# Retention stage: the pooled branch projected in front of the gate, its small products beside the gate's, heads turned ahead of the last bank

## What was changed

The weights of u are loaded and projected as the fourth block, and those of the gate as the fifth. The window products `po` lie behind the values in the middle of the gate's projection, and the group products `pw` in the middle of its second chunk, each two to a bank. ScalarE makes `yT` and `phi` ahead of the gate's evacuation; VectorE takes the moments and `plo` ahead of splitting the second chunk of the output weights. Banks are given by number. The heads' transposes lie ahead of the last bank of the second pooled chunk; the heads now use slots 4 to 7 and the pooled branch 8 to 11.

```diff
@@ -69,7 +69,7 @@
     plan += [("w_uq", 0, 3, 512 * j, 512) for j in range(3)]
     plan += [("w_ukv", 0, 2, 1024 * j, 1024) for j in range(2)]
     plan += rows("w_o", 4) + ffn("1")
-    plan += moving("ret_w_in", 0, 2560) + rows("mix_w_out", 4)[2:] + rows("mix_w_out", 4)[:2] + ffn("2")
+    plan += moving("ret_w_in", 0, 1536) + moving("ret_w_in", 2048, 512) + moving("ret_w_in", 1536, 512) + rows("mix_w_out", 4)[2:] + rows("mix_w_out", 4)[:2] + ffn("2")
     plan += stationary("pw1", 0, 2048)
     plan += rows("pw2", 4) + ffn("3")
     return plan
@@ -918,14 +918,14 @@
 
                 def scores():
                     for t in range(2):
-                        b = claim(f"rs{t}")
+                        b = claim(f"rs{t}", 6 + t)
                         e.wait_ge(*at("rkh1"))
                         for h in range(4):
                             sl = slice(128 * t, 128 * t + 128)
                             m = e.matmul(b[:, 128 * h:128 * h + 128], T.kT[:, h, sl], T.qT[:, h, sl], start=True,
                                          stop=True)
                         m.then_inc(*sig(key, f"rsm{t}"))
-                    b = claim("rst")
+                    b = claim("rst", 2)
                     e.wait_ge(*at("kd"))
                     e.wait_ge(*at("rv"))
                     for h in range(4):
@@ -935,58 +935,67 @@
 
                 def values():
                     for t in range(2):
-                        b = claim(f"bi{t}", keep=True)
+                        b = claim(f"bi{t}", 6 + t)
                         e.wait_ge(*at(f"Ms{t}"))
                         for h in range(4):
                             m = e.matmul(b[:, 128 * h:128 * h + 128], T.Ms[:, t, 128 * h:128 * h + 128],
                                          T.v[:, t, 128 * h:128 * h + 128], start=True, stop=True)
                         m.then_inc(*sig(key, f"bim{t}"))
-                    b = claim("cross", keep=True)
+                    b = claim("cross", 2)
                     e.wait_ge(*at("sta"))
                     for h in range(4):
                         m = e.matmul(b[:, 128 * h:128 * h + 128], T.qT[:, h, 128:256], T.sta[:, 128 * h:128 * h + 128],
                                      start=True, stop=True)
                     m.then_inc(*sig(key, "crossm"))
 
+                def bands():
+                    bd = T.cst("bands")
+                    for i in range(4):
+                        if i % 2 == 0:
+                            b = claim(f"po{i // 2}", 4 + i // 2)
+                        o = 256 * (i % 2)
+                        e.wait_ge(*at("ru"))
+                        e.matmul(b[:, o:o + 256], T.u[:, 0, 128 * i:128 * i + 128], bd[:, 384 * i:384 * i + 256], start=True,
+                                 stop=False)
+                        m = e.matmul(b[:, o + 128:o + 256], T.u[:, 1, 128 * i:128 * i + 128],
+                                     bd[:, 384 * i + 256:384 * i + 384], start=False, stop=True)
+                        if i % 2:
+                            m.then_inc(*sig(key, f"pom{i // 2}"))
+
+                def pooled():
+                    e.wait_ge(*at("in.pw"))
+                    for i in range(4):
+                        if i % 2 == 0:
+                            b = claim(f"pw.{i // 2}", 2 + i // 2)
+                            e.wait_ge(*at(f"yT{i // 2}"))
+                        o = 256 * (i % 2)
+                        m = e.matmul(b[:, o:o + 256], T.pw[:, 128 * i:128 * i + 128], T.yT[:, i, :], start=True, stop=True)
+                        if i % 2:
+                            m.then_inc(*sig(key, f"pw.{i // 2}"))
+
                 for i in range(5):
-                    bs = [claim(f"rp{i}.{t}", None if i else 2 + t) for t in range(2)]
+                    bs = [claim(f"rp{i}.{t}", 2 + t if i == 0 else t if i == 4 else None) for t in range(2)]
                     n = CHUNK["ret_w_in", 2 * i]
                     moving(key, n, bs, 512, 0, None, None if i else 4, None if i else lambda: turn_half(key, 4, 1))
                     if i == 3:
                         turn_qk("k", T.tk)
                     if i == 4:
                         values()
-                    moving(key, n + 1, bs, 512, 4, f"rpm{i}", 4 if i == 0 else None)
+                        bands()
+                    moving(key, n + 1, bs, 512, 4, f"rpm{i}", 4 if i == 0 else None, pooled if i == 4 else None)
                     if i == 2:
                         turn_qk("q", T.tq)
                     if i == 3:
                         scores()
-                for name in ("bi0", "bi1", "cross"):
-                    ring.kept.discard(spots[name])
-                for i in range(4):
-                    b = claim(f"po{i}")
-                    if i == 0:
-                        e.wait_ge(*at("ru"))
-                    bd = T.cst("bands")
-                    e.matmul(b[:, 0:256], T.u[:, 0, 128 * i:128 * i + 128], bd[:, 384 * i:384 * i + 256], start=True,
-                             stop=False)
-                    e.matmul(b[:, 128:256], T.u[:, 1, 128 * i:128 * i + 128], bd[:, 384 * i + 256:384 * i + 384],
-                             start=False, stop=True).then_inc(*sig(key, f"pom{i}"))
-                for i in range(4):
-                    b = claim(f"pw{i}")
-                    e.wait_ge(*at(f"yT{i}"))
-                    if i == 0:
-                        e.wait_ge(*at("in.pw"))
-                    e.matmul(b[:, 0:256], T.pw[:, 128 * i:128 * i + 128], T.yT[:, i, :], start=True,
-                             stop=True).then_inc(*sig(key, f"pwm{i}"))
                 bs = open_out(4)
                 ring.over = (0, 1, 2, 3)
                 for j in range(2):
-                    rows_out(key, 4, CHUNK["mix_w_out", j], bs, (4 + 2 * j, 5 + 2 * j),
-                             (f"plo{2 * j}", f"plo{2 * j + 1}"), j == 0, False)
-                turn_slots(key, "roT", lambda t, j: T.q[:, t, 128 * j:128 * j + 128], 4, "ro1")
+                    rows_out(key, 4, CHUNK["mix_w_out", j], bs, (8 + 2 * j, 9 + 2 * j),
+                             (f"plo{2 * j}", f"plo{2 * j + 1}"), j == 0, False,
+                             (lambda: turn_slots(key, "roT", lambda t, j: T.q[:, t, 128 * j:128 * j + 128], 4, "ro1"))
+                             if j else None)
                 for j in range(2):
-                    rows_out(key, 4, CHUNK["mix_w_out", 2 + j], bs, (8 + 2 * j, 9 + 2 * j),
+                    rows_out(key, 4, CHUNK["mix_w_out", 2 + j], bs, (4 + 2 * j, 5 + 2 * j),
                              (f"rlo{2 * j}", f"rlo{2 * j + 1}"), False, j == 1,
                              (lambda: turn_half("pe.ffn2", 5, 0)) if j else None)
 
@@ -1466,7 +1475,7 @@
             def ret_stage():
                 key, T = "act.ret", ret
                 opening(key, 4, "mixer_norm_g", 0, CHUNK["ret_w_in", 1])
-                for i, dst in enumerate((T.q, T.k, T.v, T.g, T.u)):
+                for i, dst in enumerate((T.q, T.k, T.v, T.u, T.g)):
                     n = CHUNK["ret_w_in", 2 * i]
                     hi(n + 2)
                     if i == 0:
@@ -1480,12 +1489,21 @@
                             tally.value[f"rkt{hp}.gone"] = at(f"rkh{hp}")
                     if i:
                         hi(n + 3)
+                    if i == 4:
+                        tally.value["ru"] = at("rp3.1.gone")
+                        for j in range(2):
+                            e.wait_ge(*at(f"pom{j}"))
+                            run(key, f"yT{j}", T.yT[:, 2 * j:2 * j + 2, :], cut(bank(f"po{j}")[:, :], 2), ACT.Copy)
+                            tally.value[f"po{j}.gone"] = at(f"yT{j}")
+                        for j in range(2):
+                            fill(key, f"pw.{j}", [8 + 2 * j, 9 + 2 * j], [f"phi{2 * j}", f"phi{2 * j + 1}"],
+                                 [col("pool_scale", 2 * j), col("pool_scale", 2 * j + 1)])
                     e.wait_ge(*at(f"rpm{i}"))
                     for t in range(2):
                         if i == 0:
                             e.wait_ge(*at(f"r4.{t}"))
                         run(key, f"rp{i}.{t}.gone", dst[:, t, :], bank(f"rp{i}.{t}")[:, :],
-                            ACT.Silu if i == 3 else ACT.Copy, scale=st[:, 4 + t:5 + t])
+                            ACT.Silu if i == 4 else ACT.Copy, scale=st[:, 4 + t:5 + t])
                     if i == 0:
                         e.wait_ge(*at("cos.arg"))
                         run(key, "cos", T.cs.rearrange("p a b -> p (a b)"), T.cs.rearrange("p a b -> p (a b)"), ACT.Sin)
@@ -1498,19 +1516,12 @@
                         e.wait_ge(*at("rstm"))
                         run(key, "sta", T.sta, bank("rst")[:, :], ACT.Copy)
                         tally.value["rst.gone"] = at("sta")
-                for i, name in enumerate(("rq", "rk", "rv", "rg", "ru")):
+                for i, name in enumerate(("rq", "rk", "rv")):
                     tally.value[name] = at(f"rp{i}.1.gone")
```

(53 more changed lines are left out.)

## What the kernel has to compute

```python
def retention_pool_mixer(h, positions, w_in, ret_norm_g, pool_w, pool_scale, w_out):
    proj = h @ w_in
    q, k, v, g, u = jnp.split(proj, [512, 1024, 1536, 2048], axis=-1)
    o = retention(heads(q), heads(k), heads(v), positions)   # 4 heads of 128, chunks of 128 tokens
    mu = jnp.mean(o, axis=-1, keepdims=True)
    var = jnp.mean(jnp.square(o - mu), axis=-1, keepdims=True)
    o = ((o - mu) * lax.rsqrt(var + EPS)).reshape(B, S, 512) * ret_norm_g
    ret_out = jax.nn.silu(g) * o
    pool_out = multiscale_pool(u, pool_w, pool_scale)
    return jnp.concatenate([ret_out, pool_out], axis=-1) @ w_out

def multiscale_pool(u, pool_w, pool_scale):   # windows 2, 4, 8, 16, one for each 128 columns
    for gi, w in enumerate((2, 4, 8, 16)):
        y = windowed_mean(u[..., 128 * gi:128 * gi + 128], w) - u[..., 128 * gi:128 * gi + 128]
        outs.append(jnp.einsum('bsc,cd->bsd', y, pool_w[gi]))
    return jnp.concatenate(outs, axis=-1) * pool_scale
```

## Where the time went without the edit

| | before |
|---|---|
| median of 3 runs | 1301.75 us (1301.36 to 1301.86) |
| profiled execution: its own time | 1304.7 us |
| profiled execution: span | 1302.9 us |
| PE busy | 1283.0 us (98%) |
| DVE busy | 905.1 us (69%) |
| ACT busy | 703.1 us (54%) |
| chain that ended last, on PE | 96% |
| granted TensorE clock, mean, and in 750 to 815 us | 0.994, 1.00 |

### Profiler output for the unedited kernel

The page is one execution under the profiler, slowest core; times in us unless marked ns, Lnnn a source line. Parts: engine busy times, 40 slices in busy tenths (PEclk is TensorE's granted clock), DMA queues, the critical chain, the costliest instruction groups (busy, mean ns, idle before and its releaser), DMA issues.

```text
span 1302.9 us, 17857 instructions
## 1 busy us (share of the span) xinstructions
PE 1283.0 (98%) x7112; PEld 1102.8 (85%) x7112; DVE 905.1 (69%) x1260; ACT 703.1 (54%) x1046; POOL 98.0 (8%) x136
## 2 busy tenths in 40 slices
PE   9999999999999999999999999999999999999997
PEld 8998778888888887888888887888888998888886
DVE  5967565777677684676667856766666998776665
ACT  5865454655555673654455545545456764644543
POOL 1000000000000500000000000000000770000000
PEclk9999999999999998999999999999999999999999
DMA  7543335465664202455554642666554332455551
GB/s 257 189 162 133 110 117 191 162 224 212 218 216 163 100 33 68 159 196 192 194 194 165 232 162 97 248 257 246 189 192 162 123 120 97 158 199 196 201 180 55
DMA packets 31795, 220.44 MB, mean 169 GB/s; under 512 B 3664, under 2 KB 4048, under 8 KB 5984
## 3 DMA queue, kind: packets, MB, share of 16 engines
q1 hardware_dynamic: 31712, 219.29, 46.9%
HBM read 218.23 MB, written 1.05 MB: 168 GB/s over the span
## 4 chain that ended last, share of the span: by engine, by line
PE 96%; DVE 2%; ACT 1%; issue 1%; POOL 0%; POOLq 0%; ACTq 0%; DVEq 0%
PE pb L479 24%; PE pb L446 16%; PE pb L448 16%; PE pb L447 16%; PE pb L481 12%; PE pb L1011 3%; PE pb L452 2%; PE pb L546 1%; PE pb L548 1%; PE pb L864 1%; PE pb L606 1%; PE pb L571 1%; PE pb L618 1%; PE pb L841 1%; ACT arena L1127 0%
## 5 line engine op out<-in xcount | busy, mean ns | idle before, releaser
L1622 DVE TENSOR_TENSOR wlo<-raw,whi 128x2048 fp32r<-128x2048 f32 (+1 forms) x201 | 446.2, 2220 | 202.9 <-ACT whi L1124 202.6
L479 PE MATMUL pb<-both,whi 128*128 128x512 f32 x1344 | 476.0, 398 | 0.0
L1124 ACT ACTIVATE whi<-raw 128x2048 fp32r<-128x2048 f32 (+1 forms) x196 | 372.1, 1901 | 77.5 <-PE pb L448 75.8
L481 PE MATMUL pb<-both,wlo 128*128 128x256 f32 x1344 | 377.0, 280 | 0.0
L479 PEld LDWEIGHTS pb<-both,whi 128*128 128x128 f32 x1344 | 252.4, 188 | 61.7
L446 PE MATMUL pb<-whi,both 128*128 128x512 f32 (+1 forms) x728 | 287.3, 395 | 3.7 <-DVE arena L1632 1.4
L448 PE MATMUL pb<-whi,both 128*128 128x512 f32 (+1 forms) x728 | 283.3, 389 | 0.0
L447 PE MATMUL pb<-wlo,both 128*128 128x512 f32 (+1 forms) x728 | 282.6, 388 | 0.0
L481 PEld LDWEIGHTS pb<-both,wlo 128*128 128x128 f32 x1344 | 253.7, 189 | 1.5
L1127 ACT ACTIVATE arena<-pb 128x256 f32<-128x256 f32 (+1 forms) x236 | 95.2, 416 | 243.0 <-PE pb L481 163.2
L446 PEld LDWEIGHTS pb<-whi,both 128*128 128x128 f32 x728 | 137.3, 189 | 33.5 <-issue 2.8
(11 more groups left out here) (148 smaller groups left out, 1137.7 us busy)
## 6 DMA issues: line engine op xcount, KB each, us to landing
raw<-d_ws SPq DMA_DIRECT2D x195, 1024.0 KB, 4.9
arena<-d_diag SPq DMA_DIRECT2D x5, 1024.0 KB, 7.0
raw<-d_ws SPq DMA_DIRECT2D x3, 768.0 KB, 4.3
arena<-d_c SPq DMA_DIRECT2D x1, 1060.0 KB, 4.8
xt<-d_x SPq DMA_DIRECT2D x2, 512.0 KB, 3.9
raw<-d_ws SPq DMA_DIRECT2D x2, 512.0 KB, 6.8
arena<-d_rows SPq DMA_DIRECT2D x2, 512.0 KB, 4.7
out<-arena SPq DMA_DIRECT2D x2, 512.0 KB, 2.6
```

The costliest lines, as they stand in the source:

```text
L479: e.matmul(b[:, :], wh[:, k, fs], both[:, k, :], start=k == 0, stop=k == 7, skip_group_check=True)
L481: m = e.matmul(b[:, 256:512], wl[:, k, fs], ahi[:, k, :], start=False, stop=k == 7, skip_group_check=True)
L1124: e.activation(split_parts(n)[0], raw_part(n), ACT.Copy).then_inc(*sig("act.hi", f"hi{n}"))
L1622: e.tensor_tensor(l[:, a:b], raw_part(n)[:, a:b], f32(h[:, a:b]), ALU.subtract).then_inc(*sig("dve.lo", f"lo{n}"))
```

## On the chip

About level: a run takes 0.36% less time than it did.

The changed kernel took 1299.81 us in the median of 16 runs (1296.24 to 1300.88). The kernel before took 1304.66 us in the median of 16 runs, the three told ahead of the prediction among them. Runs of either kernel scatter over some 4.7 us: five of the sixteen lie low in each (1300.94 to 1301.86 us before; 1296.24 to 1297.54 us after, these with a mean granted clock of 0.998 or 0.999 against 0.994 or 0.995 in the others), and the three early runs were all low ones. The two kernels are compared by the ratio of their times: 0.9964, with a 95% interval of 0.9954 to 0.9974. That is 0.36% or about 4.7 us (3.4 to 6.0) less.

What follows compares the result with a forecast made beforehand. TensorE was taken to bound the kernel where the change acts; its waits of 1.45, 1.39 and 1.10 us sum to 3.94 us, so 3.9 us should go, giving 1297.8 us, range 1296.7 to 1300.2.

Steps and rivals of the forecast that it cites:

- three waits of TensorE: In the retention stage: before the window products 1.45 us, behind the group products 1.39, behind the heads' transposes 1.10; each should be covered.
- All three waits lie on the chain that sets the end: Retention stage: TensorE's three standstills set the end time and sum to 3.94 us, so covering them shortens the kernel.
- The window products find u evacuated a block earlier: Before the window products: u is evacuated a whole block earlier, covering the 1.45 us wait; by steps nearer 1.6 us.
- Twelve products of the gate cover the split behind the group products: Behind the group products: twelve gate matmuls, about 2.7 us, cover the split, whose VectorE part takes 1.78 us.
- second wait: Behind the group products: TensorE idles 1.39 us while ScalarE and VectorE split their results.
- Six products behind the transposes cover the third wait, only just: Behind the heads' transposes: six matmuls, about 1.35 us, stand against the idle 1.10 us.
- third wait: Behind the transposes of the heads: TensorE idles 1.10 us.
- The gate's longer path hides under the pooled output projection: Gate's evacuation, normalising and product hide under the pooled half of the output projection, 783.76 to 794.77 us in the trace.
- The new order would make TensorE wait for the cross bank: Gate's last chunk: slower case, waiting for VectorE to free that bank or ScalarE's window copies, some 2.5 us.
- the second output chunk: Output projection: slower case, its split now lies behind the pooled pieces, some 2.5 us; with both waits and third gap, 1303.9.
- The sum, 3.9 us: Whole kernel: the time expected to go when the three waits are covered, giving 1297.8 us.
- The interruption of the gate's stream by the group products: Gate's projection: the group products interrupt a stream once more, costing some 0.1 to 0.3 us.

## Looking back

### Why the prediction was right, and where a step of it was not

The forecast was 1297.8 us from a kernel of 1301.75 us, 3.9 us less, because three waits of TensorE would be covered: before the window products, behind the group products and behind the transposes of the heads. The range, 1296.7 to 1300.2 us, held the measured 1299.81 us. That the time itself came so near is in part luck: the base of three runs was 2.9 us below the later median of the kernel before, and the gain was larger than forecast, so that the two errors partly cancel. The main cause is the one named: the change does the same products without TensorE standing still. In the stretch from the values' products to the next stage, 38.49 us became 33.81 us, PE is shown busy for all of it, and the three waits that the profile showed there (1.45, 1.39 and 1.10 us) are gone. Point by point:

- **All three waits lie on the chain that sets the end: right.** The stretch lost 4.68 us and the span 5.0 us; what follows runs as it did, only earlier. Parts of the change were also taken alone, and the stretch moved by about the cost of the wait: -1.37 us with the transposes moved alone, +1.33 us with them alone put back, -1.54 us with the group products put in other banks alone.
- **The window products find u evacuated a block earlier: right.** With the small pooled products put behind the whole gate, so that nothing lay beside them, the window products still followed the last large product by 0.23 us instead of 1.84 us. The order of the two projections is worth 1.61 us.
- **Twelve products of the gate cover the split behind the group products: they did, but most of this second wait could go without them.** The prediction took the wait for the time that ScalarE and VectorE need for the results. The kernel before put the four group products into the four banks that the output projection opens next, so its first product waited for the last of the four splits. With nothing changed but the bank numbers, 0 to 3 instead of 4 to 7, the next product came 1.77 us after the start of the group products instead of 3.28 us, with nothing beside them. The changed kernel gives them other banks too. In its own layout, with two results to a bank, the distance was 2.57 us with the small products behind the gate and 1.54 us with them beside it, so the cover is worth about 1.03 us there: in that layout the split begins 0.80 us later after the group products than with one result to a bank. The splits of the changed kernel ended at 779.41 us and its output projection began at 780.20 us, so by these times the cover would have been long enough with shared banks as well; no run shows that.
- **Six products behind the transposes cover the third wait, only just: right.** In the changed kernel the first split of the heads began at 791.23 us and the next chunk's first product followed at 791.97 us, 0.74 us later, in an unbroken row of steps. In the kernel before, where TensorE waited, the same distance was 0.63 us. The margin is 0.11 us.
- **The gate's longer path hides under the pooled output projection: right.** The heads were normalised by 785.30 us in the changed kernel, 4.4 us ahead of their transposes at 789.72 us.
- **The new order would make TensorE wait for the cross bank (which holds a product of the heads that VectorE reads out), the window copies or the second output chunk: did not happen.** The second window copy ended at 773.80 us and the cross bank was left at 771.38 us, both ahead of the group products at 775.74 us. The second output chunk was split by 781.61 us, ahead of its first product at 785.64 us.
- **The sum, 3.9 us: undersized.** The traces say 4.68 us; the interval of the timed runs, 3.4 to 6.0 us, holds both. The step that failed is taking the shown idle times as the price of the second and third wait; only the first was counted by steps. Counted from start to start, against the same hand-over in the changed kernel, the three cost 1.61, 3.28 - 1.54 = 1.74 and 2.14 - 0.79 = 1.35 us, 4.70 us together. The interruption of the gate's stream by the group products, set at 0.1 to 0.3 us, did not show as a loss: the 114 large products of the stretch took 0.09 us more and the values' products 0.08 us more, while the window products took 0.15 us less.

The idle times fall short because they are counted from the shown end of the last product, and the next one can start before that end. A large product is shown as 0.39 us long while the next one starts 0.23 us later; the group products are shown as 1.89 us while the gate's next product starts after 1.54 us, and the transposes as 1.03 us while the next product starts after 0.79 us. The Trainium skill says of this, in "Perfetto Trace Analysis", section "Tensor Engine Instruction (MATMUL, LD_WEIGHTS)", that the profiler computes a matmul's end from the instruction's size and a delay of SBUF, the on-chip memory, rather than observing it; the trace agrees in so far as a shown end of 0.39 us lies behind the next start at 0.23 us.

Of the banks the Trainium skill says, in "Perfetto Trace Analysis", section "Matmuls" under "Optimizing Tensor Performance", that independent groups of products should rotate through different banks, so that the evacuation of one overlaps the products of the next. The runs here agree: from the start of the same group products to the next product it took 3.28 us in the banks that the next group opens, and 1.77 us in others.

### What to carry to other kernels

Where a matmul waits behind a small result that is copied out, ask first whether it waits for the data or for the bank: in this kernel a change of bank numbers alone took 1.51 us off a wait that looked like the time of copy and split. Price a wait of TensorE from start to start, against the same hand-over without a wait, since the shown idle time leaves out the overlap with the last product. Then take the waits apart one by one; here moving the producer a block ahead, and putting a few large products behind the transposes each removed one, and other bank numbers removed most of the one behind the group products.

### What the runs showed of the hardware that was not expected

- The shown wait and its cost differed by about a tenth to a quarter: 1.45 us shown and 1.61 us from start to start before the window products, 1.39 and 1.74 behind the group products, 1.10 and 1.35 behind the transposes.
- A wait can be left where no idle time is shown. Where TensorE waited for the first split piece, it went on 0.63 us after VectorE's splits had begun: behind the transposes in the kernel before (796.28 and 796.91 us), with the transposes put back (789.67 and 790.30 us), and with the small pooled products behind the gate (781.00 and 781.63 us). With other banks alone it was 0.63 us as well (781.68 and 782.31 us), and the profile shows no idle time there.
- In the kernel before, the releaser named beside the wait behind the group products was VectorE's normalising of the heads, which began at 783.32 us, while the banks that the output projection opens were freed by the splits, which ended at 781.62 + 1.78 = 783.40 us; TensorE started at 783.76 us. With the group products in other banks the same product no longer waited for the last split, but started at 782.31 us, ahead of the end of the splits (783.46 us) and of the normalising altogether (begun at 783.38 us), so the wait was for those banks and not for the normalising.
- Setting small fp32 products between large ones cost next to nothing here: the 114 large products took 0.09 us more with the group products between them, at a granted clock of 1.00 in either order.
